# The last block's expert gathers: both kinds of rows in turn, half a group of four at a time

### What does this kernel compute?

```python
def chunk(hc):                                   # 128 tokens, four chunks
    q = (hc @ w_q).reshape(-1, 8, 128)
    s1 = einsum('chd,nd->chn', q[..., :64], k1); s2 = einsum('chd,nd->chn', q[..., 64:], k2)
    v1, i1 = top_k(s1, 16); v2, i2 = top_k(s2, 16)
    cand_s = (v1[..., :, None] + v2[..., None, :]).reshape(..., 256)
    cand_i = (i1[..., :, None] * 128 + i2[..., None, :]).reshape(..., 256)
    best_s, best_pos = top_k(cand_s, 16)
    expert = take_along_axis(cand_i, best_pos)
    g = softmax(best_s)
    act = gelu(einsum('cd,chkd->chk', hc, u[expert]))
    return einsum('chk,chkd->cd', g * act, v[expert])
```

### What does the change do?

The 128 picks of a tile become 16 groups of eight (before: eight of sixteen). The 64 groups of all tiles are numbered through. In step m GpSimd gathers the first rows of group m and the value rows of group m - 8, in halves of four in turn: first, value, first, value. The first eight steps have first rows alone, the last eight value rows alone. The ring's 16 slots become eight for first rows and eight for value rows. Gelu runs on eight results at a time. VectorE adds two value rows of each eight (four in the last eight groups), TensorE the others; the diagonal matrices lie in a tile that is free by then. Tiles overlap: PSUM sums alternate between two pairs of banks, the tokens' rows stay in banks 6 and 7, and the next tiles' experts are chosen in two parts of four heads, a piece in each step.

```diff
-    NK, H, B, Q = PEER_K, PEER_HEADS, 16, 4
-    NQ = B // Q
+    NK, H, B, Q = PEER_K, PEER_HEADS, 8, 4
     NG = PICKS // B
+    N, LAG = TT * NG, 8
...
+    def dve_rows(n):
+        return (0, 4) if n < N - LAG else (0, 2, 4, 6)
+    def pe_rows(n):
+        return [b for b in range(B) if b not in dve_rows(n)]
...
-        ring = S.sb("peer_ring", [P, B, D], F32, st)
+        ring = S.sb("peer_ring", [P, 2 * B, D], F32, st)
...
 gpsimd:
-                for t in range(TT):
-                    if t:
-                        pool.wait_ge(chosen.sem, chosen.at(len(parts) + t))
...
-                            rows_of(t, 0, i, q)
-                    for i in range(NG):
...
-                            rows_of(t, 1, i, q)
+                def first_rows_of(n, q):
+                    t, i = n // NG, n % NG
+                    of = parts if t == 0 else later_parts
+                    if q == 0 and i % (NG // len(of)) == 0:
+                        pool.wait_ge(chosen.sem, chosen_at(t, i // (NG // len(of))))
+                    if n:
+                        pool.wait_ge(dotted[q].sem, dotted[q].at(n * Q))
...
+                    rows_of(n, tables[0], q, 0, u_arrived[q])
+                def value_rows_of(n, q):
+                    if n:
+                        pool.wait_ge(added[q].sem, added[q].at(n))
+                        pool.wait_ge(weighed[q].sem, weighed[q].at(dve_rows_to(n, q)))
...
+                    rows_of(n, tables[1], q, B, v_arrived[q])
+                for m in range(N + LAG):
+                    for q in range(2):
+                        if m < N:
+                            first_rows_of(m, q)
+                        if m >= LAG:
+                            value_rows_of(m - LAG, q)
 tensor:
+                for m in range(LAG, N + LAG):
+                    t, i, n = m // NG, m % NG, m - LAG
+                    if 1 <= t < TT - 1 and i in (2, 3):
+                        scores(t + 1, i - 2)
...
+                    add_rows(n)
 scalar:
+                for m in range(N + LAG):
...
+                    if m < N:
+                        activate(m)
...
+                    if m >= LAG and m + 1 - LAG < N:
+                        make_diags(m + 1 - LAG)
 vector:
+                dot_group(0)
                 invert_h(3)
+                dot_group(1)
                 for n in (2, 3):
                     for piece in choose(0, *parts[n]):
                         pass
-                    dot_group(0, n - 1)
+                    dot_group(2 * n - 2)
+                    dot_group(2 * n - 1)
+                next_choice, finishing = iter(()), iter(())
+                for m in range(6, N + LAG):
+                    t, i = m // NG, m % NG
+                    if i == LAG and t:
+                        finishing = finish(t - 1)
+                        next(finishing)
+                    if m < N:
+                        dot_rows(m, 0)
+                    if (m == LAG or i == 4) and 0 < m < N and (t or m == LAG):
+                        gates(t)
+                        weigh(NG * t, m)
+                    elif m > LAG and m <= N and (t == 0 or i == 0 or i > 4):
+                        weigh(m - 1, m)
+                    if m >= LAG:
+                        sum_rows(m - LAG, 0)
+                    if m < N:
+                        dot_rows(m, 1)
+                    if m >= LAG:
+                        sum_rows(m - LAG, 1)
+                    if (m == LAG + 2 or t and i == 4) and t + 1 < TT:
+                        next_choice = itertools.chain(*(choose(t + 1, *p_) for p_ in later_parts))
+                    next(next_choice, None)
                     if t == 0:
...
                         next(next_choice, None)
+                    if i > LAG:
+                        next(finishing, None)
```

More of the change, by code:

```diff
@@ L2258, in peer_stage @@
     ident = S.const("ident")
-    NK, H, B, Q = PEER_K, PEER_HEADS, 16, 4
-    NQ = B // Q
+    NK, H, B, Q = PEER_K, PEER_HEADS, 8, 4
     NG = PICKS // B
+    N, LAG = TT * NG, 8
     scored, copied, own, exps_in, exps, chosen = (S.sig("u_" + x) for x in ("scored", "copied", "own", "exps_in", "exps", "chosen"))
[L2263 to L2268, removed]
+    acted, diags, w_staged, fin, cleared = (S.sig("y_" + x) for x in ("acted", "diags", "w_staged", "fin", "cleared"))
+    u_arrived = [S.sig(f"y_arrived{q}", pool_dma=True) for q in (0, 1)]
+    v_arrived = [S.sig(f"y_arrived{q}", pool_dma=True) for q in (2, 3)]
+    dotted = [S.sig(f"y_dotted{q}") for q in (0, 1)]
+    added = [S.sig(f"y_added{q}") for q in (0, 1)]
+    weighed = [S.sig(f"y_weighed{q}") for q in (0, 1)]
     iota = S.const("iota16")
@@ L2281, in peer_stage, with chosen_at, pe_rows_to, dve_rows_to @@
     parts = [(0, 2), (2, 4), (4, 6), (6, 8)]
+    later_parts = [(0, 4), (4, 8)]
+    def chosen_at(t, part):
+        return chosen.at(part + 1 if t == 0 else len(parts) + len(later_parts) * (t - 1) + part + 1)
+    def dve_rows(n):
+        return (0, 4) if n < N - LAG else (0, 2, 4, 6)
+    def pe_rows(n):
+        return [b for b in range(B) if b not in dve_rows(n)]
+    def pe_rows_to(n):
+        return sum(len(pe_rows(x)) for x in range(n))
+    def dve_rows_to(n, q):
+        return sum(b // Q == q for x in range(n) for b in dve_rows(x))
+    staged = [(0, LAG)] + [(n, n + 1) for n in range(LAG, NG)]
+    for t_ in range(1, TT):
+        staged += [(NG * t_, NG * t_ + 4)] + [(n, n + 1) for n in range(NG * t_ + 4, NG * (t_ + 1))]
+    def staged_at(n):
+        return w_staged.at(next(i for i, (lo, hi) in enumerate(staged) if lo <= n < hi) + 1)
+    def sum_banks(t):
+        return 4 * (t % 2)
+    def score_bank(t, hh, side):
+        if t == 0:
+            return 4 + 2 * side + hh
+        if t == 1:
+            return (4, 0)[hh] + side
+        return sum_banks(t - 1) + side
     with ExitStack() as st:
@@ L2294, in peer_stage @@
         total = S.sb("peer_total", [P, H, 1], F32, st)
-        ring = S.sb("peer_ring", [P, B, D], F32, st)
[L2296 to L2299, removed]
+        ring = S.sb("peer_ring", [P, 2 * B, D], F32, st)
+        acts = S.sb("peer_act", [P, 2, PICKS], F32, st)
+        wgt = S.sb("peer_wgt", [P, 2, PICKS], F32, st)
+        keys = S.sb("peer_keys", [P, P], F32, st)
+        diag = mix[:, 0:2, :].rearrange("p a (b n) -> p (a b) n", n=P)
         acc = S.sb("peer_acc", [P, D], F32, st)
         zero = S.sb("peer_zero", [P, BANK], BF16, st)
-        keys = diag[:, 0, :]
         ss = S.sb("tail_ss", [P, TT, 3], F32, st)
@@ L2313, in two_banks, with picks, weight @@
             return S.banks[:, b * BANK:(b + 2) * BANK]
-        def rows_at(t):
-            return two_banks(2 if t else 6)
-        sum_at = two_banks(2)
+        rows_at, sum_at = two_banks(6), two_banks(2)
+        def picks(n):
+            return slice(n % NG * B, (n % NG + 1) * B)
+        def weight(n, b):
+            at = n % NG * B + b
+            return wgt[:, n // NG % 2, at:at + 1]
         def n_turns(what, t):
@@ L2343, in _, with rows_of @@
             def _(pool):
-                def rows_of(t, phase, i, q):
+                def rows_of(n, table, q, slot, signal):
                     for b in range(q * Q, (q + 1) * Q):
[L2347 to L2350, removed]
@@ new lines, in rows_of @@
+                        at = n % NG * B + b
+                        pool.indirect_dma_start(out=ring[:, slot + b, :], out_offset=None, in_=table,
+                                                in_offset=bass.IndirectOffsetOnAxis(ap=G.expert[:, n // NG, at:at + 1], axis=0),
+                                                ).then_inc(signal.sem, 16)
+                def first_rows_of(n, q):
[5 more added lines that the diff above has]
+                        pool.wait_ge(dotted[q].sem, dotted[q].at(n * Q))
+                    else:
+                        pool.wait_ge(queried.sem, queried.at(2))
+                    rows_of(n, tables[0], q, 0, u_arrived[q])
@@ new lines, in value_rows_of @@
+                def value_rows_of(n, q):
+                    if n:
+                        pool.wait_ge(added[q].sem, added[q].at(n))
+                        pool.wait_ge(weighed[q].sem, weighed[q].at(dve_rows_to(n, q)))
+                    else:
+                        pool.wait_ge(mixed.sem, mixed.at(2 * TT))
+                    rows_of(n, tables[1], q, B, v_arrived[q])
[5 more added lines that the diff above has]
+                            value_rows_of(m - LAG, q)
@@ L2380, in _, with scores @@
             @block.tensor
             def _(pe):
-                def scores(t):
-                    if t:
-                        pe.wait_ge(copied.sem, copied.at(4 * t))
+                def scores(t, hh):
                     if t == 1:
-                        for q in range(NQ):
-                            pe.wait_ge(dotted[q].sem, dotted[q].at(Q * NG))
-                    for hd in range(H):
+                        pe.wait_ge(copied.sem, copied.at(4))
+                    elif t and hh:
```

(161 more changed lines are left out.)

45 lines of the change are left out of this document (removed).

### Where does the old version spend its time?

One profiled execution on the slowest core, in us unless ns is written; L12 is line 12 of the kernel. 1 busy time (PEld: TensorE's weight loads), 2 busy tenths in 40 slices (PEclk: granted clock), 3 DMA queues, 4 the chain that ended last, 5 costly groups with the idle time before them and its releaser, 6 DMA issues. The chain is left out here.

```text
span 4792.7 us, 44987 instructions
## 1 busy us (share of the span) xinstructions
PE 3549.5 (74%) x16692; PEld 2446.0 (51%) x16692; DVE 1889.7 (39%) x3700; ACT 540.5 (11%) x1288; POOL 1128.1 (24%) x1173
## 2 busy tenths in 40 slices
PE   8969999998677999999999959985164065056045
PEld 3455777644545888888999934663022022022012
DVE  2051231114720000000000041738877876877864
ACT  1121000122310000000000011331010010011011
POOL 0020000001410000000000000004666666657664
PEclk9969999999878999999999979787587588578578
DMA  3113774310037888898777631026989999989997
GB/s 122 42 40 106 246 251 153 113 71 0 6 124 272 305 300 300 306 308 277 258 248 257 225 91 53 1 76 250 360 329 376 374 345 376 380 328 372 381 358 310
DMA packets 534012, 1089.08 MB, mean 227 GB/s; under 512 B 37198, under 2 KB 318184, under 8 KB 533776
## 3 DMA queue, kind: packets, MB, share of 16 engines
q1 hardware_dynamic: 378580, 523.85, 32.0%
q0 software_dynamic: 150976, 546.79, 29.8%
q10 hardware_dynamic: 4348, 17.07, 0.9%
HBM read 1066.34 MB, written 21.28 MB: 227 GB/s over the span
## 5 line engine op out<-in xcount | busy, mean ns | idle before, releaser
L2492 PE MATMUL banks<-peer_ring,peer_diag 128*128 128x512 f32 x1024 | 528.2, 669 | 736.6 <-issue 365.9
L2492 PEld LDWEIGHTS banks<-peer_ring,peer_diag 128*128 128x128 f32 x1024 | 209.9, 213 | 1055.5 <-issue 840.1
L2347 POOL DMA_INDIRECT peer_ring<-in_peer_u_dram,peer_expert x512 | 482.8, 943 | 732.1 <-DVE peer_expert L2672 461.8
L2734 DVE SCALAR_TENSOR_TENSOR peer_ring<-peer_ring,banks 128x1024 f32<-128x1024 f32 x512 | 590.9, 1217 | 48.0 <-issue 35.2
L2347 POOL DMA_INDIRECT peer_ring<-in_peer_v_dram,peer_expert x512 | 491.3, 960 | 275.2 <-issue 149.8
L1725 DVE TENSOR_TENSOR experts_hid<-experts_gs,banks 128x128 f32<-128x128 f32 (+1 forms) x224 | 66.6, 298 | 1168.3 <-ACT experts_gs L1697 1165.4
L1606 PEld LDWEIGHTS banks<-rows_xt,experts_wg 128*128 128x128 f32 x3584 | 446.9, 192 | 36.9 <-issue 36.8
L1606 PE MATMUL banks<-rows_xt,experts_wg 128*128 128x128 f32 (+1 forms) x3584 | 462.3, 282 | 3.2 <-DVE rows_xt L1545 3.2
L1606 PE MATMUL banks<-rows_xt,experts_wu 128*128 128x128 f32 (+1 forms) x3584 | 461.5, 282 | 0.0
L1606 PEld LDWEIGHTS banks<-rows_xt,experts_wu 128*128 128x128 f32 x3584 | 441.4, 192 | 0.0
L2794 DVE SCALAR_TENSOR_TENSOR banks<-peer_ring,peer_wgt,banks 128x1024 f32<-128x1024 f32 x256 | 330.0, 1289 | 202.5 <-DMA peer_ring<-in_peer_v_dram,peer_expert 169.1
(11 more groups left out here) (438 smaller groups left out, 3625.2 us busy)
## 6 DMA issues: line engine op xcount, KB each, us to landing
experts_wg<-in_moe_w_gate_dram SPq DMA_DIRECT2D x112, 1024.0 KB, 5.1
experts_wu<-in_moe_w_up_dram SPq DMA_DIRECT2D x112, 1024.0 KB, 7.7
experts_wd<-in_moe_w_down_dram SPq DMA_DIRECT2D x112, 1024.0 KB, 8.0
ada_w<-in_w_ada_dram SPq DMA_DIRECT2D x12, 2048.0 KB, 8.1
ffn_wg<-in_ffn_w_gate_dram SPq DMA_DIRECT2D x22, 1024.0 KB, 5.5
ffn_wu<-in_ffn_w_up_dram SPq DMA_DIRECT2D x22, 1024.0 KB, 8.2
ffn_wd<-in_ffn_w_down_dram SPq DMA_DIRECT2D x22, 1024.0 KB, 10.0
proj_w<-in_c_w_in_dram SPq DMA_DIRECT2D x8, 2048.0 KB, 8.9
```

The costliest lines, as they stand in the source:

```text
L2347: pool.indirect_dma_start(out=ring[:, b, :], out_offset=None, in_=tables[phase], in_offset=bass.IndirectOffsetOnAxis(ap=G.expert[:, t, i * ...
L2492: last = nc.tensor.matmul(ps[hf][:, :], diag[:, b // 2, :], ring[:, b, hf * 512:(hf + 1) * 512], start=False, stop=(b == B - 1), skip_grou ...
L2734: nc.vector.scalar_tensor_tensor(ring[:, b, :], ring[:, b, :], 1.0, rows_at(t), ALU.mult, ALU.mult, accum_out=dots[:, b:b + 1]).then_inc(d ...
```

### How fast was the old version?

| | |
|---|---|
| time, median of 3 runs | 4795.89 us (4788.55 to 4800.96) |
| the profiled execution's own time | 4794.57 us |
| its span | 4792.7 us |
| busy share of the span: PE, PEld, DVE, ACT, POOL | 74%, 51%, 39%, 11%, 24% |
| q0, the queue of the gathers | 546.79 MB, 29.8% of 16 engines' span |
| first gather of a first row issued; last gather of a value row | 3240.3 us; 4758.9 us |

### What happened to the run time?

Change in run time: +1.2%.

The changed kernel takes 4857.35 us (median of 7 runs, 4847.52 to 4861.60) against 4797.85 us (8 runs) before: a ratio of 1.0121, 95% interval 1.0107 to 1.0135, about 58 us slower. A ratio with its interval is estimated from the single runs and differs a little from the quotient of the two medians. The profiled execution's span is 4855.0 us.

A forecast was written before the change was run, and what follows sets the result against it. It took the DMA transfers to bound the last expert stage. Terms of -33 - 17 + 25 + 7 gave about -18 us, leaned to -22 for recurring turns: 4774 us, range 4730 to 4820.

The forecast's parts named there:

- the first turn: First change from one phase to the other, DMA share 0.80 over 93 us: smoothing it wins some 17 us.
- later turns: Turns with lower shares recur three times, so the forecast leaned from -18 to -22 us.
- the transfers bound the stage: Last block's expert stage: gathers hold the DMA engines 94.8% of 3585 to 4770 us, leaving little idle time to win.
- 112 sums fewer on VectorE: Expert stage: 112 of 256 weighted sums, 144 us, leave VectorE, but are not on the path.
- the mixed order lifts the DMA share to 0.975: Late gathers: 1.396 instead of 1.436 us each, so 825 of them save 33 us.
- eight slots for first rows: Head, while tile 0 is still being chosen: eight slots instead of sixteen cost about 25 us, an estimate.
- eight slots for value rows: Tail, last eight groups: only eight slots serve value rows, costing another 5 to 8 us, an estimate.
- the way to the other side: Half rings of four rows too shallow: share 0.93 throughout, about 4825 us; slower by over 0.3% had chance 0.20.

### Why was the prediction wrong?

It forecast 4774 us, 22 us faster; the kernel became 58 us slower. The main cause is that at both ends, where only one kind of row is gathered, half of the ring lies idle and the other half is too shallow for one round trip. With all sixteen slots in use at both ends, and the order in the middle as changed, the kernel took 4812.05 us against 4805.48 us before, a ratio of 1.0008 instead of 1.0121: 54 of the 58 us. The tail is the larger part: sixteen slots there alone gave back 32 us, in the head alone 16 us (with an interval of about 15 us either way), and on top of the tail's 22 us.

The forecast was a sum: 33 and 17 us won in the middle and at the first turn, 25 us lost at the head, 7 us lost at the tail, and 4 us more won at later turns. By the counts of gathers issued, the kernel after won 9.6 us between the 128th gather and the 960th, lost 24.9 at the head and lost 44.3 at the tail. So two terms failed, about equally: a gain of 50 us of which at most 10 came, and a loss of 7 us that was 44.

- That the transfers bound the stage, not GpSimd's issuing nor VectorE: right in the main for the middle. With dots over 128 of 1,024 values, and sixteen slots at both ends, VectorE's busy time from 3690 to 4640 us fell from 614 to 309 us, the queue's share rose from 94.3 to 95.7% only, and the whole kernel won about 20 us. Issuing took GpSimd some 1.24 us a gather, while the middle took 1199.4 us for 832, 1.44 us each.
- That 112 sums fewer on VectorE are worth nothing by themselves: nothing speaks against it, but no run took them away alone. The sums went away, and the 832 gathers of the middle took 1199.4 us against 1209.0. The four other kernels with whole dots and the same order there took 1207.8 to 1217.5 us, so this is no difference that can be told.
- That the mixed order lifts the DMA share to 0.975 and saves 33 us, and 17 us more at the first turn: wrong, and the first of the two steps that failed. The prediction read the best windows of single phases (0.96 to 0.99) as what a long stretch could hold. The dips at the turns went, and the peaks with them. In the stretch from 3700 to 4640 us before had 94.9%, the kernel after 95.6%, and the most that any run reached was 95.7%. From 94.9 to 95.7% the 1,209 us of the middle shrink by about 10 us, so there was not much more to win.
- That eight slots for first rows cost about 25 us at the head: the size was right, 24.9 us by the count of gathers; sixteen slots there gave back 19 us by the 128th gather and 16 to 22 us of the time. The 25 had no working behind it, and 8 of the 24.9 us arise where both kinds alternate already and did not come back with sixteen slots, so that it hit so closely is in part luck.
- That eight slots for value rows cost 5 to 8 us at the tail: this is the second step that failed, and the one that made the kernel slower. It measured 44.3 us. The estimate had no trip behind it, the time from the first issue of a half of four rows to the next issue into its slots. That trip is 4.7 us of issuing, 5.3 us until the rows are there and 6.7 us until TensorE gives them back, together 16.7 us; the other half runs inside it, so it is the time for eight rows, where the transfers need 10.9. Eight times 5.8 us is 46 us. The landing time was to be seen in the trace before: the last gather was issued from 4758.90 to 4759.84 us and the sum over its half began at 4765.37, 5.5 us later. The prediction did not read it.

```profile
4758.90 0.94 POOL L2347 DMA_INDIRECT peer_ring<-in_peer_v_dram,peer_expert  x1 [0.30 <-issue]
4765.37 2.62 DVE L2794 SCALAR_TENSOR_TENSOR banks<-peer_ring,peer_wgt,banks 128x1024 f32<-128x1024 f32 x2 [2.37 <-DMA peer_ring<-in_peer_v_dram,peer_expert]
```

- That the two half rings are too shallow for a fixed order (the way to the other side, share 0.93 throughout, 4825 us): shallow rings did decide it, but only where the two halves of one kind stand alone. From 3585 to 4770 us the share was 93.4%, close to that 0.93, but as a mean of 95.6% in the middle and 0.73 in the tail. That the trip hides in the middle because up to twelve other rows can be under way meanwhile is argued from the ring's size; no run varied it.

A part of the tail feeds on itself. TensorE stood idle some 6.8 us before each trip's products; its granted clock was then at the lower level (0.50, 1.2 GHz) for the first six products before it rose, 0.73 in the mean of the tail, and the first half's eight products took 6.7 us. With sixteen slots there the idle spells were about 1.4 us, the mean clock was 0.96, and eight products took 3.70 us. The 3 us between them, eight times, are 24 of the tail's 44 us by an estimate from these rows, if every trip is like the one shown; no run changed the clock alone. Giving VectorE three of four rows instead of two, with the slots unchanged, shortened the last 64 gathers from 132.1 to 115.8 us; the kernel's time fell by 14 us, about as much as its interval.

By the Trainium skill (DMA: Bandwidth & Descriptors, section "Anatomy of one DMA — SWDGE (gpsimd) path") one DMA from GpSimd takes about 2.0 us fixed and its bytes at 436 GB/s; an estimate from that page for four gathers together is 2.0 + 2.097 MB / 436 GB/s = 6.8 us. The trace does not agree: it has 9.97 us from the first issue to the landing (4734.41 to 4744.38), of which issuing the four took 4.7 us. The measured number is used here.

### What carries over to other kernels?

Before a ring is divided among streams, work out the whole trip of a slot (issuing, landing, consumer, signal) from rows, and compare it with the time in which the transfers fill the slots; do it for the stretches in which one stream runs alone, since there the divided ring is half as deep. Let streams that start late or end early lend their slots. And read the level that a queue can hold from a long stretch, not from its best window.

### What did the runs show of the hardware?

- In the tail of the kernel after, four gathers (2.1 MB) were there 5.3 us after the end of the last issue and 10.0 us after the start of the first, with no other gather under way when it began.
- GpSimd was held some 30 times between 3480 and 4650 us by what the profile calls "remote", for about 4 us each in every kernel with the changed order (119.7 to 132.3 us in 29 to 34 waits) and about 3 us each before (91.3 us in 32). These waits did not fall when the slots came free sooner (128.4 us with whole dots, 132.3 us with short ones); what they are, these runs do not show.
- The granted TensorE clock of the tail was 0.73 in the mean at 6.8 us of idle time between groups of products and 0.96 at about 1.4 us. In the first case the products of a trip began at 0.50 (1.2 GHz) and ended at 1.00 (2.4 GHz).
